# Four slabs of a feed-forward up product as seven block products

## The diff under test

Slabs 1 to 4 of layer 0 are multiplied as seven block products too. Their weight sums are made by VectorE, which has one program order: token sums, weight sums of slabs 1 and 2, the last modulation columns, then for each slab its products and, behind those, the weight sums of the slab two further on. The sums and the partial products lie in `HELD[0]` and `HELD[1]`, where `s5_g` comes later; so the turns go behind those slabs, into and behind slabs 5 to 7. Ring and loads stay as they are.

```diff
+G_AFTER = [(5, 0), (5, 1), (6, 1), (7, 0)]
-SEVEN_UP = (1,)
+SEVEN_UP = {0: range(1, 5), 1: range(11)}
...
-        up_sums = [arena[:, after_val + KF // 2 * 4 * P:][:, 0:up_set], sum_room[:, 0:up_set]]
+        up_sums = [[ring[:, HELD[n], 0:up_set] for n in range(2)],
+                   [arena[:, after_val + KF // 2 * 4 * P:][:, 0:up_set], sum_room[:, 0:up_set]]]
...
-        first_product, with_sixth, with_seventh, with_fifth = (spare[:, T * n:T * n + T] for n in range(4))
+        partial_sums = [[a[:, T * n:T * n + T] for n in range(4)] for a in (ring[:, HELD[0], up_set:], spare)]
...
# TensorE
                 for s in range(11):
-                    if layer in SEVEN_UP:
+                    if s in SEVEN_UP[layer]:
                         arrived(("up", layer, s))
                         seven_products(("up", layer, s), up_weights(layer, s), up_blocks(),
-                                       None if s else first_blocks(layer))
+                                       first_blocks(layer) if s == SEVEN_UP[layer][0] else None)
                         continue
                     features(("up", layer, s), lambda k: h2[:, k, :], 2,
-                             first=h_tiles(5 + 2 * layer) if s == 0 else None)
+                             first=h_tiles(5 + 2 * layer) if s == 0 else None,
+                             within=(lambda: turn_g(G_AFTER.index((s, 0)))) if (s, 0) in G_AFTER else None)
                     if layer == 0 and s == 0:
                         modulation_cols(8)
-                    if layer == 0 and 4 <= s < 8:
-                        turn_g(s - 4)
+                    if layer == 0 and (s, 1) in G_AFTER:
+                        turn_g(G_AFTER.index((s, 1)))
...
# ScalarE
                 for s in range(11):
+                    if s in SEVEN_UP[layer]:
+                        copy_first(("up", layer, s), 2)
+                        continue
...
# VectorE
+            def weight_sums(s):
+
+                key = ("up", 0, s)
+                a = up_weights(0, s)
+                n = 4 * UNITS[key][0]
+
+                def add(out, x0, x1, op):
+                    return V.tensor_tensor(a[out], a[x0], a[x1], op)
+
+                dve.wait_ge(ring_full[SLOT[key]], FULL[key])
+                add("S3", "A11", "A21", ALU.subtract).then_inc(weights_summed, 1)
+                dve.wait_ge(weights_summed, n + 1)
+                add("S1", "A21", "A22", ALU.add).then_inc(weights_summed, 1)
+                dve.wait_ge(weights_summed, n + 2)
+                add("S2", "S1", "A11", ALU.subtract).then_inc(weights_summed, 1)
+                dve.wait_ge(weights_summed, n + 3)
+                add("S4", "A12", "S2", ALU.subtract).then_inc(weights_summed, 1)
...
             def ffn(layer):
                 norm(5 + 2 * layer)
-                if layer in SEVEN_UP:
+                if layer:
                     seven_up(layer)
                     seven_down(layer)
                     return
-                if layer == 0:
-                    modulation(8)
-                    copied(dve, ("cols", 8))
-                    V.tensor_scalar(aff[:, 6, :], mod2[:, 1, 32:40], 1.0, None, ALU.add).then_inc(affine_ready, 1)
+                first_sums(layer)
+                dve.wait_ge(rows_used, len(MOD_KEYS))
+                weight_sums(1)
+                weight_sums(2)
+                modulation(8)
+                copied(dve, ("cols", 8))
+                V.tensor_scalar(aff[:, 6, :], mod2[:, 1, 32:40], 1.0, None, ALU.add).then_inc(affine_ready, 1)
+                _, with_sixth, with_seventh, with_fifth = partial_sums[layer]
+                for s in SEVEN_UP[layer]:
+                    key = ("up", layer, s)
+                    with_sixth_product(key, 2)
+                    read_done(with_seventh_and_fifth(key, 2, up_out(s, 1, 1)), (key, 5))
+                    read_done(plus_product(key, 2, 2, partial_sums[layer][0], up_out(s, 0, 0)), (key, 2))
+                    read_done(plus_product(key, 4, 2, with_seventh, up_out(s, 1, 0)), (key, 4))
+                    read_done(plus_product(key, 3, 2, with_fifth, up_out(s, 0, 1)), (key, 3))
+                    if s + 2 in SEVEN_UP[layer]:
+                        weight_sums(s + 2)
```

More of the change, by code:

```diff
@@ L183 @@
 SUM_NUMBER = {"S3": 1, "S1": 2, "S2": 3, "S4": 4}
-SEVEN_UP = (1,)
+SEVEN_UP = {0: range(1, 5), 1: range(11)}
 SEVEN_DOWN = (1,)
-GATE_PAIRS = {layer: [0] + [m for s in range(6, 11) for m in (2 * s - 10, 2 * s - 11)] for layer in SEVEN_UP}
+GATE_PAIRS = {1: [0] + [m for s in range(6, 11) for m in (2 * s - 10, 2 * s - 11)]}
 def group_of(key):
@@ L636, in up_weights @@
             w = slab(("up", layer, s))
-            s3, s2, s4 = (up_sums[s % 2][:, D * n:D * n + D].rearrange("p (k m) -> p k m", m=T) for n in range(3))
+            s3, s2, s4 = (up_sums[layer][s % 2][:, D * n:D * n + D].rearrange("p (k m) -> p k m", m=T) for n in range(3))
             return {"A11": w[:, 0:4, 0:T], "A12": w[:, 4:8, 0:T], "A21": w[:, 0:4, T:BANK], "A22": w[:, 4:8, T:BANK],
@@ L914, in summed_tokens @@
         def summed_tokens(kind, layer, n):
-            before = sum(4 * (at in SEVEN_UP) + 6 * (at in SEVEN_DOWN) for at in range(layer))
+            before = sum(4 + 6 * (at in SEVEN_DOWN) for at in range(layer))
             return before + n + (4 if kind == "down" else 0)
@@ L2281, in copy_g @@
                 act.wait_ge(s5_g_turned, part + 1)
+                if part == 0:
+                    copied(act, (("up", 0, SEVEN_UP[0][-1]), 3))
                 for n in range(4):
@@ L2304, in copy_first @@
                 read_ready(act, (key, 1))
-                ins = nc.scalar.activation(first_product[:, 0:P * m_tiles], product(key, 1, m_tiles), ACT.Copy)
+                ins = nc.scalar.activation(partial_sums[key[1]][0][:, 0:P * m_tiles], product(key, 1, m_tiles), ACT.Copy)
                 if UNITS[key][1] is TOGETHER:
@@ L2379, in ffn @@
                 for s in range(11):
+                    if s in SEVEN_UP[layer]:
+                        copy_first(("up", layer, s), 2)
+                        continue
                     for c in range(2):
+                        if layer == 0 and (s, c - 1) in G_AFTER:
+                            copy_g(G_AFTER.index((s, c - 1)))
                         n = 2 * s + c
@@ L2396, in ffn @@
                             tanh(layer, m - 1)
-                    if layer == 0 and 4 <= s < 8:
-                        copy_g(s - 4)
+                    if layer == 0 and (s, 1) in G_AFTER:
+                        copy_g(G_AFTER.index((s, 1)))
                 tanh(layer, 10)
@@ L3159, in with_sixth_product @@
             def with_sixth_product(key, m_tiles):
+                first_product, with_sixth, _, _ = partial_sums[key[1]]
                 copied(dve, (key, 1))
@@ L3165, in with_seventh_and_fifth @@
             def with_seventh_and_fifth(key, m_tiles, out):
+                _, with_sixth, with_seventh, with_fifth = partial_sums[key[1]]
                 read_done(plus_product(key, 7, m_tiles, with_sixth, with_seventh), (key, 7))
@@ L3172, in sums_together @@
             def sums_together(key):
+                first_product, with_sixth, with_seventh, with_fifth = partial_sums[key[1]]
                 dve.wait_ge(first_copied, 1)
@@ L3225, in seven_up @@
             def seven_up(layer):
+                first_product, with_sixth, with_seventh, with_fifth = partial_sums[layer]
                 first_sums(layer)
@@ L3336, in finish @@
                 own.link(V.scalar_tensor_tensor(out=t, in0=t, scalar=1.0, in1=cv, op0=ALU.add, op1=ALU.mult))
-                copied(dve, (("up", layer, n // 2), n % 2))
+                if n // 2 in SEVEN_UP[layer]:
+                    for p in (2, 3, 4, 5):
+                        copied(dve, (("up", layer, n // 2), p))
+                else:
+                    copied(dve, (("up", layer, n // 2), n % 2))
                 v = flat(val[:, 2 * m:2 * m + 2, :])
```

## What the kernel has to compute

```python
D_FF_2 = 2816
def conv_ffn(h, w_up, conv_w, conv_b, w_down):
    val, gate = jnp.split(h @ w_up, 2, axis=-1)       # h 256 x 1024, w_up 1024 x 5632
    gate = causal_depthwise_conv3(gate, conv_w) + conv_b
    return (jax.nn.silu(gate) * val) @ w_down

# in each layer i of second_block
h = rms_norm_2(x) * (1.0 + sc2) + sh2
x = x + g2 * conv_ffn(h, ffn_w_up[i], ffn_conv_w[i], ffn_conv_b[i], ffn_w_down[i])
```

## Where the time went without the edit

| | before |
|---|---|
| median of 3 runs | 2055.36 us (2054.21 to 2055.71) |
| the profiled execution's own time | 2056.84 us |
| its span | 2055.0 us |
| TensorE (PE) busy | 1941.8 us, 94% |
| VectorE (DVE) busy | 696.0 us, 34% |
| ScalarE (ACT) busy | 396.7 us, 19% |
| GpSimd (POOL) busy | 356.2 us, 17% |
| mean granted TensorE clock | 0.989 |
| chain that ended last | PE 68%, DMA 22%, DVE 5%, ACT 2% |

### One profiled run, no edit

One profiled execution on the slowest core, in us unless ns is written; L12 is line 12 of the kernel. 1 busy time (PEld: TensorE's weight loads), 2 busy tenths in 40 slices (PEclk: granted clock), 3 DMA queues, 4 the chain that ended last, 5 costly groups with the idle time before them and its releaser, 6 DMA issues.

```text
span 2055.0 us, 26392 instructions
## 1 busy us (share of the span) xinstructions
PE 1941.8 (94%) x10612; PEld 1245.1 (61%) x10612; DVE 696.0 (34%) x1545; ACT 396.7 (19%) x769; POOL 356.2 (17%) x334
## 2 busy tenths in 40 slices
PE   7999999998889988999999999999999999999998
PEld 5645654433334433333343376688788888989998
DVE  3767342223222221121222245422104315352663
ACT  3125211111111111111111021221113206320221
POOL 0000000000000000000000000010663951347754
PEclk9999999999999999999999999999999999999999
DMA  9987699999999999999999995934334343335432
GB/s 374 371 304 251 264 379 407 425 423 427 428 429 428 428 429 429 428 428 427 429 429 429 419 379 202 358 132 143 111 136 145 133 169 108 125 136 175 156 114 78
DMA packets 120089, 615.53 MB, mean 300 GB/s; under 512 B 5344, under 2 KB 9568, under 8 KB 90560
## 3 DMA queue, kind: packets, MB, share of 16 engines
q1 hardware_dynamic: 118240, 604.43, 73.7%
q0 software_dynamic: 1760, 9.83, 1.3%
HBM read 613.20 MB, written 1.05 MB: 299 GB/s over the span
## 4 chain that ended last, share of the span: by engine, by line
PE 68%; DMA 22%; DVE 5%; ACT 2%; issue 1%; SPq 1%; POOL 0%; DVEq 0%; ACTq 0%; POOLq 0%
PE psum L1178 21%; DMA ring<-in_w_in_dram 21%; PE psum L1587 19%; PE psum L1197 9%; PE psum L1233 3%; DMA arena<-in_cT_dram 2%; PE psum L1542 1%; PE psum L1956 1%; PE psum L1553 1%; PE psum L1464 1%; PE psum L1737 1%; PE psum L1337 1%; PE psum L1269 1%; PE psum L1608 1%; ACT arena L2045 1%
## 5 line engine op out<-in xcount | busy, mean ns | idle before, releaser
L1587 PE MATMUL psum<-ring,arena 128*64 128x512 f32 (+1 forms) x3200 | 685.7, 602 | 66.1 <-DMA ring<-in_w_in_dram 64.5
L1587 PEld LDWEIGHTS psum<-ring,arena 128*64 128x64 f32 (+1 forms) x3200 | 222.4, 135 | 503.4 <-issue 432.2
L1178 PE MATMUL psum<-arena,ring 128*128 128x256 f32 (+1 forms) x2016 | 451.9, 387 | 1.7 <-ACT arena L2045 0.9
L1178 PEld LDWEIGHTS psum<-arena,ring 128*128 128x128 f32 x2016 | 382.4, 190 | 69.3 <-issue 17.9
L2178 ACT ACTIVATE arena<-psum 128x512 f32<-128x512 f32 (+1 forms) x144 | 79.0, 571 | 731.5 <-PE psum L1587 725.8
L3481 POOL DMA_DIRECT2D arena<-in_pos_dram x1 | 0.5, 543 | 908.1 <-PE psum L1716 908.1
L2827 DVE TENSOR_SCALAR arena<-consts,arena 128x64 f32<-128x64 f32 (+2 forms) x64 | 15.7, 310 | 318.6 <-PE psum L1587 318.6
L3625 POOL TENSOR_TENSOR ring<-ring 128x1024 f32<-128x1024 f32 (+1 forms) x42 | 112.7, 2684 | 42.0 <-PE psum L1197 28.1
L2852 DVE TENSOR_TENSOR arena<-psum,arena 128x512 f32<-128x512 f32 x60 | 38.6, 685 | 222.8 <-PE psum L1608 222.8
L1197 PE MATMUL psum<-arena,ring 128*128 128x128 f32 x894 | 104.4, 276 | 0.5 <-ACT arena L2045 0.4
L1197 PEld LDWEIGHTS psum<-arena,ring 128*128 128x128 f32 x894 | 101.9, 192 | 1.3 <-issue 0.8
(11 more groups left out here) (431 smaller groups left out, 2023.1 us busy)
## 6 DMA issues: line engine op xcount, KB each, us to landing
ring<-in_w_in_dram SPq DMA_DIRECT2D x120, 2048.0 KB, 17.1
ring<-in_w_out_dram SPq DMA_DIRECT2D x60, 2048.0 KB, 17.2
ring<-in_w_ada_dram SPq DMA_DIRECT2D x36, 2048.0 KB, 13.7
ring<-in_w_up_dram SPq DMA_DIRECT2D x22, 2048.0 KB, 7.9
ring<-in_w_ret_dram SPq DMA_DIRECT2D x12, 2048.0 KB, 16.6
ring<-in_w_down_dram SPq DMA_DIRECT2D x16, 1408.0 KB, 5.8
ring<-in_w_qkv_dram SPq DMA_DIRECT2D x4, 2048.0 KB, 20.0
ring<-in_w_in_dram SPq DMA_DIRECT2D x8, 1024.0 KB, 17.3
```

What stands on the lines that cost most here:

```text
L1178: ins = nc.tensor.matmul(bank(c)[:, at:at + n], w[:, k, m * P:m * P + P], r, start=(k == 0), stop=(k == k_tiles - 1))
L1587: ins = nc.tensor.matmul(psum[at:at + size, p, :], act[:, k, n:n + size], w, start=(k < 3 - halves), stop=(k >= KD - 3 + halves))
```

## Forecast, written ahead of the run

TensorE was taken to bound the stage: slabs 1 to 4 would take 19.7 + 17.1 + 17.1 + 12.5 = 66.4 us against 55.35, 11.1 us more on its path. Forecast 2066.8 us, range 2063.5 to 2071.5.

## Measured

Slower: a run takes 1.3% more time than it did.

The changed kernel takes 2081.52 us (median of 4 runs, 2078.76 to 2083.77) against 2054.78 us for the kernel before (4 runs); the ratio is 1.0126, 95% interval 1.0111 to 1.0140. The forecast was slower by 12 us, 2066.8 us with a range up to 2071.5; the loss is 26.7 us, more than twice that.

What follows compares the result with a forecast made beforehand.

Steps and rivals of the forecast that it cites:

- A slab of seven products costs 12.5 us where nothing waits, 1.3 us less than a straight one: Layer 0, slabs 1 to 4: block products starting 1.79 us apart give 12.5 us a slab; 5.2 us saved over four.
- Slabs 2, 3 and 4 are loaded too late for VectorE's order; slab 1 stops at product 5, slabs 2 and 3 at product 4: Layer 0: two slots delay loads, VectorE is shut 13 us from each slab's start, and TensorE waits for banks inside it.
- The four slabs take 66.4 us: TensorE in layer 0, slabs 1 to 4: 19.7 + 17.1 + 17.1 + 12.5 = 66.4 us against 55.35, 11.1 us more.
- A slab lands 7.9 us after its issue: Loads of layer 0's slabs, issued when TensorE leaves a slab: each lands 7.9 us later, and VectorE waits for it.
- Four sums take 5.1 us, with some us more if GpSimd draws them out: VectorE's weight sums per slab: four of 128x1024 at 1.22 us, 5.1 us with hand-overs; GpSimd beside it could add some us.
- The sum ends with slab 4; the turns only move: Layer 0: slab 4 runs free at 12.5 us, all 11.1 us of loss lies in slabs 1 to 4, and the turns only move.
- The other side, 5.2 us kept whole: Layer 0: if VectorE's wait overlapped more, 5.2 us stays whole, 2050.2 us; chance of faster by over 0.2%: 0.03.

## Afterwards

### Why the direction was right and the size was wrong

The main cause of the loss is VectorE's program order. The changed kernel has VectorE wait for the load of the slab two further on and make its sums before it takes the results of the slab that TensorE is multiplying. With two ring slots that load starts only when TensorE leaves a slab, so the wait falls into the next slab, whose results hold the four PSUM banks. TensorE stood 20.4 us for VectorE in slabs 1 to 3 (8.7, 6.8 and 4.9 us). With the order of VectorE's program alone changed, so that the last modulation columns come ahead of slab 2's sums and a slab's sums stand between the results of the slab before, the same loads, sums and products took 51.0 us in place of 77.7, and the kernel 2055.4 us in place of 2081.5.

The measured time is 14.7 us above the forecast of 2066.8 us. 11.3 us of that lie in the four slabs, the largest part of them in products behind a wait that ran at half speed, and some 4 us lie outside the four slabs. Point by point, what the prediction said and what became of it:

- **A slab of seven products costs 12.5 us where nothing waits, 1.3 us less than a straight one.** Right: slab 4 took 12.48 us, and slab 1, in the kernel where it alone was made of block products, 12.61.
- **Slabs 2, 3 and 4 are loaded too late for VectorE's order; slab 1 stops at product 5, slabs 2 and 3 at product 4.** Right, at each of the three places: the waits of 8.7, 6.8 and 4.9 us stand in front of just these products. The forecast of slower came from here.
- **The four slabs take 66.4 us.** Wrong, 77.7. The step that failed most is the time of the products behind a wait: the sum had 1.79 us for each of them, as in an undisturbed row. The eight such products (four in slab 1, two each in slabs 2 and 3) took 9.9 + 5.5 + 6.1 us in place of 14.3 by the sum's own rate, 7.2 us more, and the granted clock of those slabs was 0.79 to 0.84. The granted clock fell to 0.50 within each wait, 4.9 to 8.7 us long, and TensorE worked at that level, the lower of its two, 1.2 GHz, for some 3 to 5 us behind it. This was paid three times. With dummy matmuls put into the waits the clock stayed at 1.00, the four slabs took 71.0 us, and the kernel was 7.7 us faster although it did more work. The Trainium skill, page "TensorE: Matmul & The Clock Gate", section "What's actually happening", says that the engine's array is at half clock when idle and that activity releases it; the first product behind each wait, 3.7 to 3.8 us against 1.95, agrees.
- **A slab lands 7.9 us after its issue.** Two of the three took 9.1 and 9.3 us, which adds 2.6 us. The 7.9 was the median of 22 loads; even the kernel before had one of 9.1. Slab 2's load took 7.8 us before and 9.1 us in the changed kernel, with VectorE's order changed and with the waits filled alike. Why it took longer wasn't tried.
- **Four sums take 5.1 us, with some us more if GpSimd draws them out.** They took 5.7, 6.0 and 5.5 us, 1.9 us more in all; one operation took 1.22 to 1.64 us. GpSimd's operations of the same stretch went from 0.62 up to 1.6 us, so both were drawn out; TensorE waited for nothing of GpSimd's in this stretch. The Trainium skill, page "SBUF — State Buffer", section "Who interferes with whom", says that a VectorE instruction with two SBUF inputs contends with a GpSimd instruction that reads SBUF; these two kinds are that pair, and the trace agrees. The prediction named this term, at some us, but its sum has next to none of it: 2055.4 + 11.1 is 2066.5, and the forecast was 2066.8.
- 7.2 + 2.6 + 1.9 = 11.7 us, against the 11.3 by which the stage missed its 66.4. The 0.4 over lies in hand-overs and in where the pieces are cut, and wasn't traced further.
- **The sum ends with slab 4; the turns only move.** The second half is right, the first wrong by about 4 us: the stage accounts for 22.4 of the 26.7 us. The five kernels with block products in layer 0 were 3.3 to 5.5 us slower than their stage accounts for, even the one with slab 1 alone (2058.2 us, its stage 1.3 us shorter than before's). The turns of the input powers don't carry this: moved alone they gave 2054.6 us. The traces point behind layer 0: from its end to the start of layer 1's up product all five kernels with such products took 145.0 to 146.7 us, while before took 145.0 in one execution and 141.0 in another. The clock fell between 1740 and 1780 us in the first and not in the second. From the end of layer 1's up product to the end of the span it is 84.7 to 86.7 us in these five, against 84.1 to 84.6 us in three traces of kernels without. Over all executions the mean granted clock was 0.987 with slab 1 alone made of block products, 0.989 before and 0.990 with the turns moved alone. That the block products of layer 0, with the sums and copies that go with them, bring some 4 us is shown by the times of five kernels against before and against one that has only the moved turns. That it lies in these stretches rests on single traces, and before itself has both forms. How the block products do it stays open.
- **The other side, 5.2 us kept whole.** It didn't come, but the order that would give it exists: with VectorE's order changed the stage took 51.0 us, 4.3 us under before. The 4 us behind the stage took it back, and the kernel was level with before (2055.4 against 2054.8 us).

### What to carry to other kernels

When work is added to an engine that looks idle (VectorE was busy 0.61 of 55.35 us), look at where its program waits, not at how busy it is: one wait for a late load, ahead of the reads that free the banks, stopped the engine that bounds the kernel. Put such a wait behind the reads that the running product needs; here that was worth 26 us for the same work. And where a forecast has TensorE standing for times like these (4.9 to 8.7 us), the slow products behind each wait belong into the sum, here 1.9 to 2.7 us for each.

### What the runs showed that was not expected

- Filling waits of 8.7, 6.8 and 4.9 us with dummy matmuls made the kernel 7.7 us faster, though the same loads and the same sums still held its products up.
- The same kernel, the one before, had a granted clock of 0.87 in 1740 to 1780 us in one execution and of 1.00 in another, with TensorE busy 39.4 and 39.2 of the 40 us; the stage took 145.0 and 141.0 us. A change that saves 1 to 5 us can't be judged here by one execution of each.
